# The first layer's gate and up products in 2x2 quads, every second quad by Strassen's seven products, with part of the weight sums on GpSimd

**Trace summary.** How to read it: one execution, slowest core, us unless ns; L and a number is a source line. 1 busy time by engine, 2 the same in 40 slices (tenths; PEclk the granted TensorE clock), 3 DMA queues, 4 the chain that set the end, 5 groups by cost and what they waited for, 6 DMA issues and landing times.

```text
span 3026.1 us, 43716 instructions
## 1 busy us (share of the span) xinstructions
PE 3007.8 (99%) x15628; PEld 2542.6 (84%) x15628; DVE 2001.6 (66%) x2384; ACT 1548.0 (51%) x2053; POOL 61.1 (2%) x98
## 2 busy tenths in 40 slices
PE   9999999999999999999999999999999999999999
PEld 8888888888888888888888888888888788788887
DVE  6677766655555555777767656555665768888664
ACT  6655657444444444655657455555554555444543
POOL 0000000000000000000000000000000010000000
PEclk9999999999999999999999999999999999999999
DMA  9764555655556555554555666666666555676555
GB/s 332 242 192 160 187 168 183 215 189 193 188 188 193 189 193 188 180 183 159 188 167 182 214 216 207 202 202 213 210 207 208 161 197 183 222 231 224 166 193 173
DMA packets 167928, 596.82 MB, mean 197 GB/s; under 512 B 18845, under 2 KB 26201, under 8 KB 164953
## 3 DMA queue, kind: packets, MB, share of 16 engines
q1 hardware_dynamic: 150432, 545.33, 55.1%
q10 hardware_dynamic: 14888, 36.86, 3.5%
q0 software_dynamic: 2464, 12.67, 1.3%
HBM read 577.99 MB, written 17.07 MB: 197 GB/s over the span
## 4 chain that ended last, share of the span: by engine, by line
PE 89%; DVE 6%; ACT 2%; DVEq 1%; issue 1%; ACTq 0%; DMA 0%; POOLq 0%; POOL 0%; SPq 0%
PE acc L744 24%; PE acc L746 24%; PE acc L745 23%; PE acc L750 3%; PE acc L759 2%; PE acc L762 2%; PE acc L761 2%; DVE lo L2108 2%; PE acc L752 2%; PE tp L848 1%; PE tp L890 1%; DVE sr L2938 0%; PE tp L1337 0%; ACT lg L1539 0%; PE tp L1082 0%
## 5 line engine op out<-in xcount | busy, mean ns | idle before, releaser
L2108 DVE TENSOR_TENSOR lo<-raw,hi 128x1024 fp32r<-128x1024 f32 x1032 | 1245.2, 1214 | 775.9 <-ACT hi L1395 764.8
L1395 ACT ACTIVATE hi<-raw 128x1024 fp32r<-128x1024 f32 x1032 | 1078.7, 1051 | 1133.2 <-PE acc L746 941.7
L744 PE MATMUL acc<-hi,xhl 128*128 128x512 f32 (+2 forms) x2472 | 958.4, 388 | 3.2 <-DVE xhl L2266 1.3
L746 PE MATMUL acc<-hi,xhl 128*128 128x512 f32 (+2 forms) x2472 | 951.1, 385 | 0.0
L745 PE MATMUL acc<-lo,xhl 128*128 128x512 f32 (+2 forms) x2472 | 950.6, 385 | 0.0
L744 PEld LDWEIGHTS acc<-hi,xhl 128*128 128x128 f32 x2472 | 464.3, 188 | 97.7 <-DVE lo L2108 5.2
L746 PEld LDWEIGHTS acc<-hi,xhl 128*128 128x128 f32 x2472 | 464.2, 188 | 92.5
L745 PEld LDWEIGHTS acc<-lo,xhl 128*128 128x128 f32 x2472 | 464.6, 188 | 89.0
L744 PE MATMUL acc<-hi,hTh 128*128 128x512 f32 x640 | 249.1, 389 | 0.0
L746 PE MATMUL acc<-hi,hTl 128*128 128x512 f32 x640 | 249.0, 389 | 0.0
L745 PE MATMUL acc<-lo,hTh 128*128 128x512 f32 x640 | 249.0, 389 | 0.0
(11 more groups left out here) (471 smaller groups left out, 3008.2 us busy)
## 6 DMA issues: line engine op xcount, KB each, us to landing
raw<-in_stream SPq DMA_DIRECT2D x1032, 512.0 KB, 4.2
turn_scratch<-made ACTq DMA_DIRECT2D x8, 1024.0 KB, 6.9
gpost<-in_post_g POOLq DMA_DIRECT2D x6, 1024.0 KB, 7.1
rotc<-turn_scratch ACTq DMA_DIRECT2D x8, 512.0 KB, 6.2
rots<-turn_scratch ACTq DMA_DIRECT2D x8, 512.0 KB, 8.1
u_stack<-u_scratch ACTq DMA_DIRECT2D x24, 128.0 KB, 4.5
h<-in_mem ACTq DMA_DIRECT2D x2, 1024.0 KB, 7.6
xT<-in_x_cols ACTq DMA_DIRECT2D x4, 512.0 KB, 7.3
```

The costliest lines, as they stand in the source:

```text
L744: nc.tensor.matmul(o, ah, high, start=first, stop=False)
L746: last = nc.tensor.matmul(o, al, high, start=False, stop=final)
L1395: nc.scalar.activation(hi[s][:, :, 0:w], raw[s][:, :, 0:w], ACT.Copy).then_inc(hi_done, 1)
L2108: nc.vector.tensor_tensor(lo[s][:, :, 0:w], raw[s][:, :, 0:w], hi[s][:, :, 0:w].bitcast(F32), ALU.subtract).then_inc(split_done, 1)
```

**Old kernel.**

- time, median of 3: 3027.13 us
- span of the profiled execution: 3026.1 us
- PE busy: 3007.8 us (99%)
- PEld busy: 2542.6 us (84%)
- DVE busy: 2001.6 us (66%)
- ACT busy: 1548.0 us (51%)
- POOL busy: 61.1 us (2%)
- PE share of the chain that ended last: 89%
- DVE `lo<-raw,hi`, all 1032: 1245.2 us, 1214 ns each
- ACT `hi<-raw`, all 1032: 1078.7 us, 1051 ns each

**Reference program.**

```python
def swiglu(h, w_gu, w_down):
    gu = jnp.einsum('bsd,dcf->bscf', h, w_gu)
    return jnp.einsum('bsf,fd->bsd', jax.nn.silu(gu[:, :, 0]) * gu[:, :, 1], w_down)
...
    for l in range(DEPTH):
        ...
        ff = swiglu(rms_norm(h, f_pre_g[l]), f_w_gu[l], f_w_down[l])
        h = h + rms_norm(ff, f_post_g[l])
```

**Change tried.** In the first layer, for blocks 1 to 10, gate and up are computed together. The host interleaves their units: a gate unit, then the up unit of the same rows with its two chunks swapped. Two chunks of the inner width by two tiles of tokens, by (gate, up), make a 2x2 by 2x2 product. Every second such quad is made in seven products (`seven`, 21 matmuls), the others in the usual eight (`eight`, 24 matmuls). The seven need four sums of weight chunks and four sums of inputs. The inputs' sums are made once (`mix_inputs`). Of the weight sums, GpSimd makes two in one instruction of 2x512 elements for each partition once both units are loaded and the sums' buffers are free; VectorE makes the other two one after the other, one of them in place in the raw slot; ScalarE and VectorE then split the sums (three more chunks) before the second unit counts as split. Eight PSUM banks hold the partial products; ScalarE and VectorE combine them at the end of a block. The transposes of block j move behind two down products of block j-1. `h2h` and `h2l` get other places, and the next layer's parameters are loaded later, since `h2l` now lies on the rows that they fill.

The diff, cut to its core:

```diff
@@ quads (plan) @@
+QUADS = {LG[f"gate{j}"].unit + 4 * m + k: (4 * (j - 1) + m + 1, k)
+         for j in range(1, NJ) for m in range(4) for k in range(2)}
+
+
+def quad_of(pos, u):
+
+    return QUADS.get(u, (0, None)) if pos.layer == 0 else (0, None)
...
@@ buffers @@
-        raw = [sb(f"raw{s}", [P, KU, W]) for s in range(SLOTS)]
+        raw_pair = [sb(f"raw_pair{n}", [P, 2 * KU, W]) for n in range(SLOTS // 2)]
+        raw = [raw_pair[s // 2][:, KU * (s % 2):KU * (s % 2 + 1), :] for s in range(SLOTS)]
...
@@ helpers @@
+        def after_units(eng, pos, j, n):
+
+            eng.wait_ge(unit_used, pos.n("unit", LG[f"gate{j}"].unit + n + SLOTS))
+
+        def seven_banks(j):
+
+            g, up = LG[f"gate{j}"], LG[f"up{j}"]
+            first, second = acc[g.parity], acc[up.parity]
+            late, early = [tp[(LTP["h0"] + n) % 2][:, :, :].rearrange("p (a b) t -> p a (b t)", b=2) for n in range(2)]
+            return {"p1": first[:, 0, :], "q6": first[:, 1, :], "q5": second[:, 0, :], "q7": second[:, 1, :],
+                    "p2": early[:, 0, :], "q3": early[:, 1, :], "q4": late[:, 0, :], "q8": late[:, 1, :]}
+
+        def hidden_halves(layer, j):
+
+            if layer == 0:
+                return (h2h, h2l) if j % 2 else (hTh, hTl)
+            return (h2h, h2l) if j == NJ - 1 else (hTh, hTl)
...
@@ tensor: across, down @@
                 def across(pos, j):
                     pe.wait_ge(gated, pos.n("gated", j + 1))
-                    transposes(pos, LTP[f"h{j}"], [(c, t, hm[j % 2][:, t, c * P:(c + 1) * P])
+                    src = hm[j % 2] if layer else hm[0]
+                    transposes(pos, LTP[f"h{j}"], [(c, t, src[:, t, c * P:(c + 1) * P])
                                                    for c in range(4) for t in range(NT)])
 
                 def down(pos, j):
                     after_turn(pe, pos, LTP[f"h{j}"])
                     for n in range(4):
-                        if n == 3 and j == NJ - 2:
+                        if n == 3 and j == NJ - 2 and layer:
                             across(pos, NJ - 1)
-                        product(pos, LG[f"down{j}_{n}"], hTh, hTl)
+                        elif n == 2 and not layer:
+                            across(pos, j + 1)
+                        product(pos, LG[f"down{j}_{n}"], *hidden_halves(layer, j))
...
@@ tensor: layer 0 @@
+                def three(o, ah, al, b, start, stop):
+                    nc.tensor.matmul(o, ah, b[0], start=start, stop=False)
+                    nc.tensor.matmul(o, ah, b[1], start=False, stop=False)
+                    return nc.tensor.matmul(o, al, b[0], start=False, stop=stop)
+
+                def seven(pos, j, n, o, enter=None):
+
+                    s, m = (LG[f"gate{j}"].unit + 2 * n) % SLOTS, n // 2
+                    begin, end = n == 0, n == 6
+                    near, far = slice(0, P), slice(P, 2 * P)
+                    b11, b21 = [(hi[s][:, k, :], lo[s][:, k, :]) for k in range(KU)]
+                    b22, t4 = [(hi[s + 1][:, k, :], lo[s + 1][:, k, :]) for k in range(KU)]
+                    t1, t3, t2 = [(sums_h[:, k, :], sums_l[:, k, :]) for k in range(3)]
+                    mixed = [(x_mixed_h[:, k, m, :], x_mixed_l[:, k, m, :]) for k in range(4)]
+                    pe.wait_ge(split_done, pos.n("unit", LG[f"gate{j}"].unit + 2 * n + 1 + SLOTS))
+                    three(o["p1"], xh[:, 2 * n, near], xl[:, 2 * n, near], b11, begin, end)
+                    three(o["p2"], xh[:, 2 * n + 1, near], xl[:, 2 * n + 1, near], b21, begin, False).then_inc(unit_used, 1)
+                    pe.wait_ge(split_done, pos.n("unit", LG[f"gate{j}"].unit + 2 * n + 2 + SLOTS))
+                    if n == 0 and j == 1:
+                        pe.wait_ge(mixed_done, 1)
+                    three(o["q3"], *mixed[0], b22, begin, False)
+                    three(o["q6"], *mixed[2], t2, begin, end)
+                    if enter is not None:
+                        enter()
+                    three(o["q5"], *mixed[1], t1, begin, end)
+                    three(o["q7"], *mixed[3], t3, begin, end)
+                    if n == 0:
+                        after_turn(pe, pos, LTP[f"h{j - 1}"])
+                    three(o["q4"], xh[:, 2 * n + 1, far], xl[:, 2 * n + 1, far], t4, begin, False).then_inc(unit_used, 1)
+
+                def eight(pos, j, n, o):
+
+                    for k, (top, bottom) in enumerate((("p2", "q4"), ("q3", "q8"))):
+                        u = LG[f"gate{j}"].unit + 2 * n + k
+                        s = u % SLOTS
+                        pe.wait_ge(split_done, pos.n("unit", u + 1 + SLOTS))
+                        for t, name in enumerate((top, bottom)):
+                            part = slice(t * P, (t + 1) * P)
+                            for c in range(KU):
+                                place_ = 1 - c if k else c
+                                last = three(o[name], xh[:, 2 * n + c, part], xl[:, 2 * n + c, part],
+                                             (hi[s][:, place_, :], lo[s][:, place_, :]),
+                                             name == "q8" and n == 1 and c == 0, n == 7 and c == 1)
+                        last.then_inc(unit_used, 1)
+
+                def gate_up(pos, j, begin=False):
+
+                    g, up = LG[f"gate{j}"], LG[f"up{j}"]
+                    o = seven_banks(j)
+
+                    def enter():
+                        if begin:
+                            across(pos, 0)
+                        pe.wait_ge(acc_read[up.parity], pos.n("acc", up.turn + 1))
+
+                    pe.wait_ge(acc_read[g.parity], pos.n("acc", g.turn + 1))
+                    if begin:
+                        after_turn(pe, pos, LTP["fpre2"])
+                        after_turn(pe, pos, LTP["fpre3"])
+                    else:
+                        after_turn(pe, pos, LTP[f"h{j - 1}"])
+                    for n in range(0, 8, 2):
+                        seven(pos, j, n, o, None if n else enter)
+                        eight(pos, j, n + 1, o)
...
@@ tensor: the order of layer 0 @@
+                else:
                     for j in (1, 2):
-                        hidden(Pos(layer, turn), j)
-                for j in (NJ - 2, NJ - 1):
-                    hidden(pos, j)
+                        gate_up(pos, j, j == 1)
+                        down(pos, j - 1)
+                    with pe.Fori(1, (NJ - 1) // 2 - 1) as turn:
+                        for j in (1, 2):
+                            gate_up(Pos(layer, turn), j)
+                            down(Pos(layer, turn), j - 1)
+                    for j in (NJ - 2, NJ - 1):
+                        gate_up(pos, j)
+                        down(pos, j - 1)
...
@@ scalar: split @@
         @block.scalar
         def _(act):
             def split(pos, u):
-                s = u % SLOTS
+                s, (quad, part) = u % SLOTS, quad_of(pos, u)
                 act.wait_ge(raw_loaded[s], pos.n("raw", 16 * (u // SLOTS + 1)))
                 act.wait_ge(unit_used, pos.n("unit", u + 1))
+                if part == 1:
+                    act.wait_ge(sums_made, pos.n("quad", quad))
                 w = width_of(pos, u)
                 nc.scalar.activation(hi[s][:, :, 0:w], raw[s][:, :, 0:w], ACT.Copy).then_inc(hi_done, 1)
+                if part == 1:
+                    nc.scalar.activation(sums_h[:, :, :], sums[:, :, :], ACT.Copy).then_inc(sums_high, 1)
...
@@ scalar: gate_up @@
+                def gate_up(pos, j):
+                    units.before(pos, LG[f"gate{j}"], 13, LU + SLOTS)
+                    act.wait_ge(gated, pos.n("gated", j))
+                    after_units(act, pos, j, 14)
+                    nc.scalar.activation(sg[:, 0, :], seven_banks(j)["p1"], ACT.Copy).then_inc(part_copied, 1)
+                    units.ahead(pos, LG[f"up{j}"])
+                    act.wait_ge(gate_sums, pos.n("seven", j))
+                    for t in range(NT):
+                        last = nc.scalar.activation(sg[:, t, :], sg[:, t, :], ACT.Silu, scale=rs[:, t:t + 1])
+                    last.then_inc(gate_acts, 1)
+                    units.ahead(pos, LG[f"down{j - 1}_1"])
+                    across(pos, j)
+                    units.ahead(pos, LG[f"down{j - 1}_3"])
...
@@ vector: split @@
             def split(pos, u):
-                s = u % SLOTS
+                s, (quad, part) = u % SLOTS, quad_of(pos, u)
+                if part == 0:
+                    dve.wait_ge(pair_sums, pos.n("quad", quad))
+                    b = raw_pair[s // 2]
+                    nc.vector.tensor_tensor(sums[:, 2, :], sums[:, 0, :], b[:, 2, :], ALU.add)
+                    dve.drain()
+                    nc.vector.tensor_tensor(b[:, 3, :], sums[:, 2, :], b[:, 1, :], ALU.add).then_inc(sums_made, 1)
                 dve.wait_ge(hi_done, pos.n("unit", u + 1))
                 w = width_of(pos, u)
```

(180 more changed lines are left out.)

**After the run.** New time over old: 1.0099, so slower.

The kernel with the change took 3057.55 us (median, 3056.04 to 3058.53), against 3027.11 us before: ratio 1.0099, 95% interval 1.0085 to 1.0113, so it is 30 us slower. It contains 12 matmuls fewer in each of ten blocks, and more than they gave was lost in waits.

A forecast was written before the change was run, and what follows sets the result against it. TensorE was taken to bound the kernel where the change acts; -27 us for matmuls, + 10 x 1.4 for block stalls, + 2 for mixed inputs gave -11 us: 3016 us, range 3000 to 3046.

The forecast's parts named there:

- loop of waits: Second unit of a seven-product quad, load to load: 10.6 to 11.9 us against TensorE's 10.2 us, three turns a block.
- 2.2 us of head start: At each block's entry, from the down products: about 2.2 us, subtracted once from the block's three loop stalls.
- TensorE's saving: Gate and up: 12 of 192 matmuls fewer in each of ten blocks, 120 x 0.226 = 27 us, all on the path.
- upper bound: Loop length of 11.9 us, with GpSimd's instruction at two times VectorE's 1.22 us; a block then stalls 2.9 us.
- The terms without GpSimd: In the loop: load 3.3 us, VectorE adds 1.4, ScalarE's high parts 2.5, VectorE's low part 1.75, handovers 0.5: 9.4 us.
- GpSimd's 2x512-element add: GpSimd's sums in the loop, priced by no row: assumed one to two times VectorE's 1.22 us.
- strongest other way: GpSimd takes 3 us or waits over SBUF: loop 12.4 us, block stalls 4.4 us, 3046 us; slower had 0.35.
- The start of the stage, put at 2 us: Mixed inputs, made by VectorE in the midst of block 0's gate and up: 2 us added.

**Why the forecast of 3016 us was wrong.**

The forecast was 11 us faster; the kernel became 30 us slower. The main cause: each seven-product quad closes a loop of waits (load of its second unit 3.3 us, GpSimd's sums 2.4, two VectorE sums 1.5, ScalarE's high parts 2.4, VectorE's low part of the sums 1.8, handovers 0.3) of 11.7 us, against 10.2 us that TensorE works meanwhile. It turns three times in a block. With only the slot freed before the last of these steps, all work and its order kept, the kernel took 3028.8 us in place of 3057.6 us; with GpSimd's step made by VectorE, which shortens the loop to 10.47 us, it took 3013.3 us. The forecast had this loop. What failed is the 2.2 us of head start that it subtracted in every block: with the change as it was, nothing of them was there.

**TensorE's saving: right.** 120 matmuls at 0.226 us are 27 us. With all sums on VectorE a block takes 63.7 us against 66.2 before; 10 x 2.5 = 25 us of it are seen. (That kernel as a whole is 14 us faster than the one before, since the start of the stage costs it time too.)

**The loop and its mechanism: right; its length near the upper bound.** The terms without GpSimd were put at 9.4 us and measured 11.7 - 2.4 = 9.3 us. GpSimd's 2x512-element add was put between 1.22 and 2.44 us, and 2.0 us of it went into the forecast, which makes 11.4 us in all; it measured 2.39 us. The Trainium skill, "GPSIMD Engine Reference", section 3.1, gives 4497 ns for a two-input float32 add of 2048 elements; half of it is an estimate of 2.25 us for 1024. The trace agrees with that price within 0.15 us. The longer loop is worth 3 x 0.3 us a block, some 10 us in all.

**The head start of 2.2 us at the entry of a block: the step that failed.** Three turns of 1.5 us less 2.2 would be 2.3 us a block; it was 4.9. The forecast took the head start from the down products alone and named nothing else that VectorE and GpSimd have to do there. The traces show what was left of it. First the kernel with the change, then the one with all sums on VectorE, each time the low part of a block's first sums and TensorE's first matmul that needs it:

```profile
685.98 1.75 DVE L2271 TENSOR_TENSOR sums_l<-sums,sums_h 128x1536 fp32r<-128x1536 f32 x1
687.79 0.50 PE L1296 MATMUL tp<-hi,x_mixed_h 128*128 128x512 f32 x1
```

```profile
678.18 1.75 DVE L2275 TENSOR_TENSOR sums_l<-sums,sums_h 128x1536 fp32r<-128x1536 f32 x1
680.83 0.39 PE L1296 MATMUL tp<-hi,x_mixed_h 128*128 128x512 f32 x1
```

With the change the matmul starts 0.06 us behind the low part, which is the handover, and some 0.2 us later than TensorE could have: the head start is nothing, and three turns of 1.5 us and these 0.2 us are nearly all of the 4.9 us. With all sums on VectorE the matmul starts 0.90 us behind the low part; three turns of 0.27 us just use that up, and TensorE hardly waits. It is so in all blocks from the second on (0.05 to 0.08 us with the change, 0.90 to 0.94 us with all sums on VectorE). VectorE's timeline of the kernel with the change, at the entry of a block:

```profile
676.57 1.23 DVE L2849 TENSOR_TENSOR hTl<-tp,hTh 128x1024 fp32r<-128x1024 f32 x1 [0.71 <-ACT hTh L1961]
677.71 1.21 DVE L2267 TENSOR_TENSOR lo<-raw_pair,hi 128x1024 fp32r<-128x1024 f32 x1
681.21 0.69 DVE L2262 TENSOR_TENSOR sums<-sums,raw_pair 128x512 f32<-128x512 f32 x1 [2.28 <-POOL sums L3364]
...
683.72 1.21 DVE L2875 TENSOR_TENSOR y<-y,acc 128x1024 f32<-128x1024 f32 x1
...
688.79 1.21 DVE L2875 TENSOR_TENSOR y<-y,acc 128x1024 f32<-128x1024 f32 x1
```

and GpSimd's:

```profile
677.86 3.31 POOL L3364 TENSOR_TENSOR sums<-raw_pair 128x1024 f32<-128x1024 f32 x1 [29.12 <-DMA raw_pair<-in_stream]
```

The add of a down product into y stands ahead of the low parts and holds them up by about 1 us, in both kernels. The low part at 677.71 holds GpSimd up: 3.1 to 3.5 us for the first sums in seven of the ten blocks, in place of 2.39. In two others GpSimd started first and that low part took 3.4 us in place of 1.22; these blocks were as long. VectorE's first 512-element sum starts 6.77 us after the block's transposes (681.21 - 674.44); with all sums on VectorE it started 5.70 us after them (673.40 - 667.70). All that follows is 1.07 us late, and so the head start of 0.9 us is gone. Of the 4.7 us a block by which GpSimd's part is dearer than VectorE's (68.4 - 63.7), the longer loop is 3 x 1.25 = 3.75 us (11.72 against 10.47) and the entry about 1 us. The two parts come from traces; no run has one without the other.

**GpSimd and VectorE shutting each other out: named in the forecast's strongest other way, with the wrong step in it.** For a slower GpSimd or for waits over SBUF it took a loop of 12.4 us and gave 3046 us. The loop was shorter than that and the time still longer, since the 2.2 us of head start were subtracted there too. The shared access is real: where GpSimd was given useless adds that nobody waits for, beside a kernel with all sums on VectorE, the time rose from 3013.3 to 3070.7 us, and VectorE's sums of 0.69 us took 1.37 us. The Trainium skill, "SBUF — State Buffer", section "SBUF: two separate sides", says that of a VectorE instruction with two SBUF inputs and a GpSimd instruction that reads SBUF the one that starts first keeps the other out for the whole of it. The trace agrees: in the kernel with the slot freed early, a low part that started 0.4 us into a GpSimd add of 2.38 us ended 1.08 us after it. But in the kernel as changed this is the smaller part: away from the entry of a block VectorE stands idle while GpSimd works, since its next step waits for GpSimd anyway. At the entry it is 3.31 - 2.39 = 0.9 us by the trace, or 1.1 us where GpSimd started first: an estimate of about 9 us in nine blocks.

**The start of the stage, put at 2 us: 8 us.** The 2 us stood for making the mixed inputs, and TensorE did not wait for these at all. The transposes of block 0 moved into the midst of the first quad, and there TensorE waited 5.0 us for VectorE, which clears y (3.47 us) before it makes the hidden rows:

```profile
545.18 3.47 DVE L2856 MEMSET y<- 128x4096 f32 x1 [0.80 <-issue]
548.57 1.28 DVE L2861 SCALAR_TENSOR_TENSOR hm<-acc,small,sg 128x512 f32<-128x512 f32 x2
549.96 1.97 PE L897 MATMUL tp<-ident,hm 128*128 128x128 f32 x8 [5.00 <-DVEq L2864]
```

TensorE's granted clock fell during this idle (0.90 over 545 to 550 us) and was 0.52 over 550 to 556 us, nearly all of it at the lower level of 1.2 GHz; the matmuls there started 0.43 us apart in place of 0.23, which with the slower transposes is about 3 us. With y cleared behind the hidden rows the kernel took 3053.6 us in place of 3057.6 us. Only 2.3 us of this are seen at the start in the traces, since a second wait of 3.0 us came up, for the low part of the transposed rows. The clock fell in that kernel as well, to 0.72 over the same stretch, after a shorter idle; and with the slot freed early it was 0.72 after the same idle of 5.0 us. What sets the length of the slow stretch stays open.

The sum with measured terms: -27 for the matmuls, +49 for ten blocks (10 x 4.9), +8 for the start, that is +30 us. Between forecast and measurement lie 41 us: about 25 for the head start (ten times the 2.2 us that were not there and 0.3 us that TensorE lost before the loop began to turn), 10 for the longer loop, and 6 for the start of the stage.

**What to carry to other kernels.**

Where a slot is freed only behind a chain of steps on several engines, add up the loop from one load to the next and hold it against the bottleneck engine's time for the same work: busy shares (71% for VectorE and 5% for GpSimd here) do not show it. Then look for the step that need not be in the loop, before you give a step of it to an idle but slower engine: here one semaphore moved ahead of the sums' low part was worth 29 us, and taking the idle engine out of the loop was worth 44 us. A head start is to be read off the whole queue of every engine at that place, with everything else that it has to do in order.

**What was not expected of the hardware.**

Adds on GpSimd that nobody waits for doubled VectorE's two-operand adds (0.69 to 1.37 us), and GpSimd's lengthened as well (1.04 us at the shortest, 1.8 us beside VectorE's): 57 us over 40 quads. An idle of 5.0 us on TensorE was followed by 0.43 us between matmuls for about 4 us, at a granted clock of 0.52; with the slot freed early the same idle was followed by 0.72 over the same stretch.
